# Attention sums on four column tiles of TensorE with half of the queries each, in a diffusion layer on 8 cores

## What was changed

The values stay as they are: two tiles of 64 columns, a head each. The sums of a head are now made in two tiles of 32 columns, one for each half of the queries, so a part has four sum matmuls of half the length in place of two. In the neighbourhood steps the halves are the even and the odd rows of the grid; elsewhere they are the first and second 64 of each 128 queries. A sum then stands 32 times over and only 256 columns wide, so the copy to `osb` takes 768 columns and Ln and Exp take 256. Eight DMA copies on SyncE's queue, of 32 partitions by 256 numbers each, spread the reciprocals to 64 channels by 512 queries. GpSimd's product becomes an item of its own in the plan (`mul`), at least two steps after `div`; SyncE's other work on the projections moves behind `div` in the plan (`over`).

```diff
@@ the plan
         if s.no in FILL:
             fillers(FILL[s.no])
+        if rooted and rooted[0][1] <= s.no - 2:
+            plan.append(("mul", rooted.pop(0)[0]))
         if ended:
+            rooted.append((ended[0], s.no))
             plan.append(("div", ended.pop(0)))
+            plan += late
+            late.clear()
@@ helpers
-        osb = put("osb", [128, 2, 2, 512], F32, R0 + 66560)
+        osb = put("osb", [128, 2, 768], F32, R0 + 66560)
+        def half_of(s, h, where, out, prob):
+            if s.kind == "na":
+                rows, cols = where
+                k = (h - rows.start) % 2
+                prob = prob.rearrange("p (r c) -> p r c", c=cols.stop - cols.start)[:, k::2]
+                return grid(out)[:, (rows.start + k) // 2:(rows.stop + 1 - h) // 2, cols], prob
+            at0, end = (where.start or 0) // 128 * 64, (where.stop or TILE) // 128 * 64
+            return out[:, at0:end].rearrange("p (b j) -> p b j", j=64), prob.rearrange("p (b h j) -> p b h j", h=2, j=64)[:, :, h]
@@ TensorE, values and sums of a step
-                        for b in (4, 5):
-                            for hh in range(2):
-                                o = banks[b][64 * hh:64 * hh + 64, :]
-                                out = grid(o)[:, where[0], where[1]] if s.kind == "na" else o[:, where]
-                                mm = e.matmul(out, values(s, hh, blk) if b == 4 else one64[:], p_tile(s)[:, hh, off:off + n],
-                                              start=s.first and i == 0, stop=s.final and i == len(todo) - 1,
-                                              skip_group_check=True)
+                        opens, closes = s.first and i == 0, s.final and i == len(todo) - 1
+                        for at0 in range(0, 128, 64):
+                            hh, o = at0 // 64, banks[4][at0:at0 + 64, :]
+                            out = grid(o)[:, where[0], where[1]] if s.kind == "na" else o[:, where]
+                            e.matmul(out, values(s, hh, blk)[:, at0 % 64:at0 % 64 + 64], p_tile(s)[:, hh, off:off + n],
+                                     start=opens, stop=closes, skip_group_check=True)
+                        for hh in range(2):
+                            for h in range(2):
+                                o = banks[5][64 * hh + 32 * h:64 * hh + 32 * h + 32, 0:256]
+                                out, prob = half_of(s, h, where, o, p_tile(s)[:, hh, off:off + n])
+                                mm = e.matmul(out, one64[:, 0:32], prob, start=opens, stop=closes, skip_group_check=True)
@@ ScalarE
-                    if n >= 2:
-                        e.wait_ge(y_done, n - 1)
                     e.wait_ge(o_ev, n + 1)
                     add = 0.0 if s.br == 0 else es[:, s.c:s.c + 1]
-                    e.activation(rstd[:, n % 2, :], osb[:, n % 2, 1, :], AF.Ln, bias=add, scale=1.0).then_inc(o_ln, 1)
+                    e.activation(osb[:, n % 2, 512:768], osb[:, n % 2, 512:768], AF.Ln, bias=add, scale=1.0).then_inc(o_ln, 1)
...
@@ VectorE
-                    e.tensor_copy(osb[:, n % 2], ps[:, 4:6, :]).then_inc(o_ev, 1)
+                    e.tensor_copy(osb[:, n % 2], ps.rearrange("p b n -> p (b n)")[:, 4 * TILE:4 * TILE + 768]).then_inc(o_ev, 1)
@@ GpSimd
-                elif what == "div":
+                elif what == "mul":
                     s = p[1]
                     n = s.unit
-                    e.wait_ge(o_rec, n + 1)
+                    e.wait_ge(d_rec[n % 2], 16 * RECS * (n // 2 + 1))
...
@@ SyncE
+            def spread(s):
+                n = s.unit
+                if n >= 2:
+                    e.wait_ge(y_done, n - 1)
+                e.wait_ge(o_rec, n + 1)
+                for hh in range(2):
+                    for h in range(2):
+                        for k in range(2):
+                            at0, src = 64 * hh + 32 * k, 64 * hh + 32 * h
+                            e.dma_start(out=rstd[at0:at0 + 32, n % 2, 256 * h:256 * h + 256],
+                                        in_=osb[src:src + 32, n % 2, 512:768]).then_inc(d_rec[n % 2], 16)
```

More of the change, by code:

```diff
@@ L331, in build @@
     before_att = list(B.freed)
-    steps, units, biased, bands, steps_end, ended = [], [], [], [0], {}, []
+    steps, units, biased, bands, steps_end, ended, rooted = [], [], [], [0], {}, [], []
+    late = []
     slots = {"turn": 0, 0: None, 1: None, 2: None}
@@ L351, in fillers @@
             plan.append(("pj",) + key)
+            late.append(("over",) + key)
     queue = [s for br in range(2) for c in range(4) for s in steps_of(br, c)]
@@ L416, in build @@
         if ended:
+            rooted.append((ended[0], 0))
             plan.append(("div", ended.pop(0)))
@@ L419, in build @@
         done += 1
+    rooted.append((ended[0], 0))
     plan.append(("div", ended.pop(0)))
+    for s, _ in rooted:
+        plan.append(("mul", s))
+    plan += late
     unit_of = {(u.br, u.c, u.t): u.unit for u in units}
@@ L467, in build @@
         d_kv = [sem(f"d_kv{i}") for i in range(2)]
+        d_rec = [sem(f"d_rec{i}") for i in range(2)]
         d_dup = [sem(f"d_dup{i}") for i in range(NT)]
@@ L636, in queries @@
             return qn[s.c % 2][:, tsl(s.t)] if s.br == 0 else qs_tile(s.c, s.t)
+        RECS = 8
         def pe(e):
@@ L997, in act @@
                         e.wait_ge(a_es, 1)
-                    if n >= 2:
-                        e.wait_ge(y_done, n - 1)
                     e.wait_ge(o_ev, n + 1)
                     add = 0.0 if s.br == 0 else es[:, s.c:s.c + 1]
-                    e.activation(rstd[:, n % 2, :], osb[:, n % 2, 1, :], AF.Ln, bias=add, scale=1.0).then_inc(o_ln, 1)
+                    e.activation(osb[:, n % 2, 512:768], osb[:, n % 2, 512:768], AF.Ln, bias=add, scale=1.0).then_inc(o_ln, 1)
                     e.wait_ge(o_ln, n + 1)
-                    e.activation(rstd[:, n % 2, :], rstd[:, n % 2, :], AF.Exp, scale=-1.0).then_inc(o_rec, 1)
+                    e.activation(osb[:, n % 2, 512:768], osb[:, n % 2, 512:768], AF.Exp, scale=-1.0).then_inc(o_rec, 1)
                 elif what == "mg":
@@ L1297, in pool @@
                                         ALU.add).then_inc(sq_add, 1)
-                elif what == "div":
+                elif what == "mul":
                     s = p[1]
                     n = s.unit
-                    e.wait_ge(o_rec, n + 1)
+                    e.wait_ge(d_rec[n % 2], 16 * RECS * (n // 2 + 1))
                     e.wait_ge(o_ev, n + 1)
-                    dst, o, r = yT[:, 4 * s.br + s.c, tsl(s.t)], osb[:, n % 2, 0, :], rstd[:, n % 2, :]
+                    dst, o, r = yT[:, 4 * s.br + s.c, tsl(s.t)], osb[:, n % 2, 0:TILE], rstd[:, n % 2, :]
                     if s.br == 0 and s.t < 4:
-                        dst = dst.rearrange("p (r c b) -> p r b c", r=8, b=4)
-                        o, r = [a.rearrange("p (r b c) -> p r b c", r=8, b=4) for a in (o, r)]
+                        dst = dst.rearrange("p (r h c b) -> p r h b c", r=4, h=2, b=4)
+                        o = o.rearrange("p (r h b c) -> p r h b c", r=4, h=2, b=4)
+                        r = r.rearrange("p (h r b c) -> p r h b c", r=4, h=2, b=4)
+                    else:
+                        dst, o = [a.rearrange("p (r h j) -> p r h j", r=4, h=2) for a in (dst, o)]
+                        r = r.rearrange("p (h r j) -> p r h j", r=4, h=2)
                     e.tensor_tensor(dst, o, r, ALU.mult).then_inc(y_done, 1)
@@ L1388, in sp @@
                     load_cs(2)
-                elif p[0] == "pj":
+                elif p[0] == "div":
+                    spread(p[1])
+                elif p[0] == "over":
                     key = p[1:]
```

## The program it belongs to

```python
# mixer A: neighbourhood of 8 x 16 latent keys with a bias, plus all 256 context keys
p = softmax_f32(jnp.concatenate([nb_logits, ctx_logits], axis=-1))
out = (jnp.einsum('bhrqik,brikhd->brqhd', p_nb, v_blk)
       + jnp.einsum('bhrql,blhd->brqhd', p_ctx, cv))
# mixer B: band of 3 x 128 keys, plus the context keys, plus a sink in the softmax
p = softmax_f32(jnp.concatenate([band_logits, ctx_logits, sink_col], axis=-1))
out = (jnp.einsum('bkgnqj,bnjkd->bnqkgd', p_band, v_band)
       + jnp.einsum('bkgnql,blkd->bnqkgd', p_ctx, cv))
# prompts: plain attention over their own 256 keys
merged = sigmoid(g_na) * (y_na @ w_branch_na) + sigmoid(g_swa) * (y_swa @ w_branch_swa)
```

## Baseline

| | |
|---|---|
| time, median of 3 runs | 1852.92 us (1850.83 to 1852.92) |
| the profiled execution's own time | 1851.34 us |
| its span, slowest core (core 4) | 1849.7 us |
| TensorE busy | 1769.3 us (96%) |
| VectorE, ScalarE, GpSimd busy | 1132.3, 639.2, 258.6 us |
| granted TensorE clock, mean of core 4 | 0.988 |
| share of TensorE in the chain that ended last | 86% |
| eviction of two banks to `osb`, 128x1024 (40 of them) | 1.21 us each |
| product into `yT` on GpSimd, 128x512 (40) | 1.28 us each |

### One profiled run, no edit

One profiled execution on the slowest core, in us unless ns is written; L12 is line 12 of the kernel. 1 busy time (PEld: TensorE's weight loads), 2 busy tenths in 40 slices (PEclk: granted clock), 3 DMA queues, 4 the chain that ended last, 5 costly groups with the idle time before them and its releaser, 6 DMA issues.

```text
span 1849.7 us, 30495 instructions; the slowest of 8 cores (1841.6 to 1849.7 us)
## 1 busy us (share of the span) xinstructions
PE 1769.3 (96%) x10123; PEld 814.6 (44%) x10123; DVE 1132.3 (61%) x1603; ACT 639.2 (35%) x938; POOL 258.6 (14%) x259
## 2 busy tenths in 40 slices
PE   1999999999999999999999999999999999999997
PEld 0434444444444444455434444444444444444443
DVE  1456666666664755667784333458766666666577
ACT  2562111111114756777994222255411111111154
POOL 2000000000003200226661000041100000000042
PEclk7999999999999999999999999999999999999998
DMA  9944313334212552542215111251031111111113
GB/s 193 230 80 68 69 35 69 69 58 72 43 33 94 141 114 60 90 102 52 77 58 126 33 20 35 70 136 47 1 69 35 30 29 20 27 35 35 35 69 160
DMA packets 22645, 130.25 MB, mean 70 GB/s; under 512 B 2656, under 2 KB 4448, under 8 KB 13024
## 3 DMA queue, kind: packets, MB, share of 16 engines
q0 software_dynamic: 14112, 83.02, 25.0%
q1 hardware_dynamic: 8384, 45.29, 6.8%
HBM read 178.67 MB, written 23.59 MB: 109 GB/s over the span
## 4 chain that ended last, share of the span: by engine, by line
PE 86%; DMA 4%; DVE 3%; ACT 3%; issue 3%; POOL 0%; DVEq 0%; ACTq 0%; POOLq 0%
PE ps L700 38%; PE ps L653 21%; PE ps L718 19%; PE ps L857 4%; PE ps L810 2%; DMA adas<-w_ada 2%; DMA bias<-bias 1%; DVE tmpn L1090 1%; ACT hT L952 1%; DMA wslot<-f1w 1%; DVE xT L1084 1%; PE ps L670 1%; PE ps L686 1%; DVE xT L1114 1%; ACT sqb L931 0%
## 5 line engine op out<-in xcount | busy, mean ns | idle before, releaser
L700 PE MATMUL ps<-hT,wslot 128*128 128x512 bf16 x3520 | 824.8, 379 | 5.5 <-ACT hT L952 5.3
L1114 DVE SCALAR_TENSOR_TENSOR xT<-ps,scal,xT 128x512 f32<-128x512 f32 x768 | 543.7, 745 | 209.3 <-PE ps L718 203.2
L700 PEld LDWEIGHTS ps<-hT,wslot 128*128 128x128 bf16 x3520 | 344.4, 98 | 423.3 <-issue 11.3
L718 PE MATMUL ps<-actb,wslot 128*128 128x512 bf16 x1760 | 443.9, 379 | 6.7 <-DVE actb L1102 3.4
L962 ACT ACTIVATE sgb<-ps 128x512 f32<-128x512 f32 x220 | 131.2, 596 | 804.1 <-PE ps L700 803.8
L1102 DVE TENSOR_TENSOR actb<-ps,sgb 128x512 bf16<-128x512 f32 x220 | 152.1, 691 | 200.1 <-PE ps L700 183.7
L718 PEld LDWEIGHTS ps<-actb,wslot 128*128 128x128 bf16 x1760 | 170.4, 98 | 214.1 <-issue 13.5
L653 PE MATMUL ps<-hT,w_g 128*128 128x512 bf16 x640 | 144.7, 379 | 0.0
L1202 DVE TENSOR_TENSOR tmpn<-ps,tmpn 128x512 f32<-128x512 f32 x80 | 55.2, 692 | 120.5 <-PE ps L653 116.8
L952 ACT ACTIVATE hT<-tmpn,scal 128x512 bf16<-128x512 f32 x120 | 82.0, 716 | 73.8 <-DVE tmpn L1090 56.2
L1013 ACT ACTIVATE tmpn<-ps 128x512 f32<-128x512 f32 x80 | 47.7, 597 | 154.4 <-PE ps L653 154.4
(11 more groups left out here) (123 smaller groups left out, 1249.3 us busy)
## 6 DMA issues: line engine op xcount, KB each, us to landing
adas<-w_ada POOLq DMA_DIRECT2D x17, 1024.0 KB, 9.0
wslot<-f1w POOLq DMA_DIRECT2D x11, 1024.0 KB, 9.7
wslot<-f2w POOLq DMA_DIRECT2D x11, 1024.0 KB, 7.9
scrX<-xT SPq DMA_DIRECT2D x5, 2048.0 KB, 7.7
xT<-scrX SPq DMA_DIRECT2D x5, 2048.0 KB, 13.2
xT<-x_fm POOLq DMA_DIRECT2D x8, 1024.0 KB, 44.0
y_fm<-xT SPq DMA_DIRECT2D x8, 1024.0 KB, 4.1
csT<-c_cs SPq DMA_DIRECT2D x15, 512.0 KB, 3.6
```

Source lines behind the costliest of these rows:

```text
L700: mm = e.matmul(banks[u.b], wv[:, c, j * 128:(j + 1) * 128], hT[:, c, tsl(t)], start=(c == 0), stop=(c == 7))
L718: mm = e.matmul(banks[u.b], wdv[:, j, dc * 128:(dc + 1) * 128], act_in[:, j, :], start=(g1 == groups[0] and j == 0), stop=(g1 == g and j = ...
L1114: e.scalar_tensor_tensor(xT[:, HOME[t], dc, :], banks[u.b], scal[:, ph, 2, dc, kind(t):kind(t) + 1], xT[:, HOME[t], dc, :], ALU.mult, ALU. ...
```

## Measured

Run time went up by 3.9%.

The changed kernel takes 1.0394 times the time before (95% interval 1.0377 to 1.0411), some 73 us more: 1922.4 and 1928.0 us, against 1852.8 us. In some runs the cores of a die ran at a lower granted clock (in two of this one's four, at 2080.7 and 2096.6 us, which puts the median over all four at 2004.4 us), and such runs are left out of every comparison.

The account below looks back on a forecast made before the run. The prediction took TensorE to bound both attentions: 54 us of added shape changes less 18 us of streaming gave +36 us, with some microseconds more for small parts, hence 1893 us, 8 in 10 between 1846 and 1914.

Parts of the forecast that it names:

- 504 extra changes at 0.107 us: TensorE, between values and sums: 320 more tile shape changes in the first attention, 184 in the second, 54 us added.
- 18.2 us of streaming: TensorE's sums in both attentions: half of 43,600 and 44,000 columns at 2.4 GHz no longer streamed, 18.2 us saved.
- some microseconds for small parts: TensorE's sums in small parts: limited by issue, they add some microseconds more to the +36 us.
- The worry about issue: TensorE's small parts: sums already take 20 ns a matmul; four for every two perhaps go no faster than that.
- the eight copies, the later product and the shorter eviction: Work behind the sums, off TensorE: said to lie beside TensorE's work and move little; no size given.
- everything at the full clock: TensorE in both attentions: taken as busy nearly always at the full granted clock, 2.4 GHz for the streaming saved.
- What ScalarE was given back: ScalarE, close behind TensorE in the second attention (98.0 us): Ln and Exp shrink from 512 to 256 columns.

## Afterwards

### Why the prediction was wrong

The prediction was 1893 us, with a range of 1846 to 1914; the kernel took about 1926 (1.0394 times 1852.8). The direction was right, the size was not: +40 us forecast, +73 measured.

**Two causes of much the same size make the kernel slower, and the prediction priced one of them.** The first is that TensorE changes its tile shape between values and sums. With the new sums alone, on the old kernel's plan and with no copies by DMA, the kernel took 1891.7 us, some 40 more than the kernel before on the same chip. The second is the way behind the sums: eight small copies a unit on SyncE's queue, what stands behind them there, and the later product. With the sums back on two tiles of 64 columns and all of that kept, the kernel took 1898.8 us, some 47 more.

**The first cause was foreseen and sized well, in part by luck.** The tile shape changes between values (128 rows by 64 columns) and sums (128 by 32), in each part of each step. The prediction counted 504 extra changes at 0.107 us, took off 18.2 us of streaming, and came to +36, with some microseconds for small parts. With the same matmuls in an order that has 320 changes fewer (in each step first all values, then all sums) the kernel with the new sums alone took 1852.9 us in place of 1891.7. 38.8 us for 320 changes is 0.12 us each, where the prediction took 0.107; in one step of small parts at full clock it is 0.113 us each. Some 4 of the 38.8 us go by an estimate to the clock, which in the first attention dipped with the shapes in turn and did not with the shapes grouped. The prediction's few microseconds for small parts stood for a limit of issue that was not there, and happened to cover this. The Trainium skill (TensorEngine Tiling (Array Packing), Key Properties) says that a change of tiling mode drains TensorE, and the trace agrees, with 0.113 us at each change between 64 and 32 columns, against 0.107 at those the kernel before had.

**The worry about issue was unneeded.** The prediction feared that small matmuls issue no faster than 20 ns each. Sixteen sum matmuls of 23 to 31 columns, grouped, took 0.24 us to the next start; less one shape change of 0.107 us that is 0.13 us, or 8 ns each. The same page (Instruction Overhead) gives each matmul some 60 cycles of overhead, which at 2.4 GHz is by estimate 25 ns. The sixteen took far less than sixteen times that, but each of the four tiles had only four of them, 32 ns for each on its tile, so the trace fits such an overhead where those of different tiles overlap.

**The step that failed: "the eight copies, the later product and the shorter eviction lie beside TensorE's work and move little".** They move 33 us, the difference between about 1926 us and the 1892 us of the sums alone. The copies are small, 32 KB each, and land 1.9 us after issue in the median; what was not counted is their issue. Each takes 0.6 us on SyncE's queue, 5 us for a unit, and a unit of the second attention took 5.7 us on average before (113.7 us for 20). The copies of the rotated keys and the rotary tables come from the same queue, and they also stand behind the copies' own wait for the reciprocals. In the second attention TensorE waited 10.0 us for rotary work held up by tables and 6.2 us for keys. Three runs show it, by the time of the second attention, which was 113.7 us before, 157.3 us with the change and 124.4 us with the new sums alone. With the sums back on 64 columns and everything else of the change kept, it was still 148.2 us. With two copies in place of eight it was 134.5. With all eight, but keys and tables issued from GpSimd's queue, it was 133.5, and the whole kernel took 1904 to 1907 us. The change also moves SyncE's other work behind the reciprocal in the plan; what that costs without the copies stays open.

**The clock made it dearer.** The prediction priced everything at the full clock. After 6 us in which TensorE was busy for 0.19 us, the next 10 us of matmuls went at a granted clock of 0.50 (1.2 GHz). From 900 to 940, 940 to 980 and 980 to 1020 us, within the second attention, the clock was 0.78, 0.88 and 0.91, where it was 1.00 before. Busy time times the missing share of the clock, added over windows of 2 us, gives an estimate of its cost in the second attention: 19.9 us on the slowest core and 11 to 15 us on the others. TensorE's idle time there rose by 16.9 us on the slowest core, from 5.4 to 22.3. So by this estimate about half of what the copies cost in the second attention came by way of the clock.

**The causes do not add up, as they hide one another.** The way behind the sums alone cost 47 us and the shape changes alone 40, but both together 73. Where TensorE is slower, the copies have more time: in both attentions together it waited for the copy to `osb` for 16.6 us with the sums back on 64 columns, and for 3.9 us with the whole change.

**What ScalarE was given back bought nothing that the waits show.** The shorter Ln and Exp were real (0.42 to 0.50 us in place of 0.63 to 0.73), but TensorE's waits in the changed second attention name keys, rotary work and the copy to `osb`, and never ScalarE.

### What to carry to other kernels

Count changes of tile shape, not only columns: on TensorE each cost 0.11 to 0.12 us here, as much as streaming 256 to 290 columns at 2.4 GHz, so matmuls of one shape belong together, and a narrower tile pays only if its run saves more than the two changes around it. Even grouped, the halved sums only broke even. For small transfers on a queue that other work needs, count issues and waits ahead of them: eight copies of 32 KB took 5 us of SyncE's queue in a unit of 5.7 us, though they moved few bytes. And price a wait of TensorE at more than its length: the five stretches at half the clock in the second attention each came after a wait of 1 to 6 us.

### What the runs showed that was not expected

- A copy of 32 partitions by 1 KB within the core's own memory takes 0.59 us of its issuing queue in the median (0.51 us at least, 2.0 us at most), no less than a table load of 512 KB (0.52 us in the median).
- The same copies landed in 1.9 us in the median, but with weights and tables streaming in they needed 7.0 us in the changed kernel and 5.5 us with the sums back on 64 columns. With those faster sums that held up `osb`, and TensorE waited up to 8.3 us for it at a time.
- Matmuls on 32-column tiles start every 8 ns when they stand in a row. The cost of short tiles was in the shape changes between them: grouped, with 184 changes more (20 us at 0.107 us each) and 18.2 us of streaming less, the kernel came out 2 us from the kernel before.
- The granted clock dipped for a few us around 730 us with TensorE busy all the while (0.87 from 730 to 743 us) in the profiled cores of two runs, the new sums alone and the whole change with two copies. With the new sums alone every one of the eight cores shows such a dip somewhere between 728 and 870 us, and with the parts grouped none does in the first attention. Why the clock falls there stays open.
